# The nz weight steps placed between the steps of the hf products in a two-layer attention, recurrence and convolution kernel

## What was changed

The 16 nz steps leave their place behind `hi1` and stand one by one behind the hf steps; the last three stand together between the two steps of `hf7`. Being inside `hi0`..`hi1`, they get their low part from GpSimd. All work that was counted in steps from the hf heads is now counted in steps other than nz (`plus`), so it stays at the same hf or hi step. The nz products have bank 3 to themselves, the hf products share the other three. The sigmoid of `nz0` comes at the head step of `hf4`, that of `nz1` at the head step of `hf7`, ahead of the head's own sigmoids; VectorE multiplies it there with nz into `stage`, and the attention output is multiplied with `stage` near the end of `hi1`. The weights on the host are laid out in the new order.

```diff
-    + [(f"hf{h}", "keys") for h in range(HEADS)] + [("hi1", "values")] + [(n, "tokens") for n in ("nz0", "nz1", "hz0", "hz1")]
+    + [(f"hf{h}", "keys") for h in range(HEADS)] + [("hi1", "values")] + [(n, "tokens") for n in ("hz0", "hz1")]
...
+BETWEEN = {(f"hf{h}", part): [("nz0", 2 * h + part)] for h in range(NT) for part in range(2)}
+BETWEEN |= {(f"hf{h}", part): [("nz1", 2 * (h - NT) + part - 1)] for h in range(NT, 7) for part in range(2) if (h, part) != (NT, 0)}
+BETWEEN |= {("hf7", 0): [("nz1", part) for part in (5, 6, 7)]}
...
+        for part in range(KINDS[kind]):
+            work.append((name, kind, part))
+            work += [(n, "tokens", at) for n, at in BETWEEN.get((name, part), ())]
...
+        elif name[:2] == "hf":
+            banks[name] = ((int(name[2]) + 1) % (NT - 1),)
...
+    banks |= {"nz0": (NT - 1,), "nz1": (NT - 1,)}
...
-ON_POOL = [FIRST["hi0"] <= i < FIRST["nz0"] or any(i - FIRST[f"ple{l}"] in (5, 7) for l in range(2)) for i in range(STEPS)]
+ON_POOL = [FIRST["hi0"] <= i <= LAST["hi1"] or any(i - FIRST[f"ple{l}"] in (5, 7) for l in range(2)) for i in range(STEPS)]
...
+PACED = [i for i, (name, _, _) in enumerate(WORK) if name[:2] != "nz"]
+
+
+def plus(t, n):
+
+    return PACED[PACED.index(t) + n]
...
-DECAY_AT = [at + (1 if h < HEADS - 1 else 2) for h, at in enumerate(HEAD_AT)]
+DECAY_AT = [plus(at, 1 if h < HEADS - 1 else 2) for h, at in enumerate(HEAD_AT)]
...
-TURNS |= {f"y{j}": LAST[n] + 2 for j, n in enumerate(("nz0", "nz1", "hz0", "hz1"))}
+TURNS |= {"y0": LAST["hi1"] + 2, "y1": LAST["hi1"] + 5, "y2": LAST["hz0"] + 2, "y3": LAST["hz1"] + 2}
...
                     if t == HEAD_AT[h]:
                         name = f"hf{h}"
                         act.wait_ge(*gemm_done(t))
+                        if h in (NT, HEADS - 1):
+                            j = h // (HEADS - 1)
+                            act.wait_ge(*turned(f"hq{j}"))
+                            f(stage[j][:, :], g(f"nz{j}"), ACT.Sigmoid).then_inc(S("z_sg"), 1)
...
+                    if t == HEAD_AT[h] and h in (NT, HEADS - 1):
+                        j = h // (HEADS - 1)
+                        dve.wait_ge(S("z_sg"), j + 1)
+                        tt(stage[j][:, :], stage[j][:, :], g(f"nz{j}"), ALU.mult).then_inc(S("nz_silu"), 1)
...
+                    if j < 2 and t == LAST["hi1"] - 2 + j:
+                        dve.wait_ge(S("pv_taken"), UNITS)
+                        dve.wait_ge(S("nz_silu"), j + 1)
+                        tt(y, y, stage[j][:, :], ALU.mult).then_inc(S("y_ready"), 1)
```

More of the change, by code:

```diff
@@ L82 @@
     + [(f"out1_{c}", "tokens") for c in range(NB)] + [("ple1", "ple")] + [(f"gate1_{c}", "tokens") for c in range(NB)])
+BETWEEN = {(f"hf{h}", part): [("nz0", 2 * h + part)] for h in range(NT) for part in range(2)}
+BETWEEN |= {(f"hf{h}", part): [("nz1", 2 * (h - NT) + part - 1)] for h in range(NT, 7) for part in range(2) if (h, part) != (NT, 0)}
+BETWEEN |= {("hf7", 0): [("nz1", part) for part in (5, 6, 7)]}
 def laid_out():
-    first, last, work, banks, before, user = {}, {}, [], {}, {}, [None] * NT
+    work, banks, before, user = [], {}, {}, [None] * NT
     turn = 0
     for name, kind in NAMES:
-        first[name] = len(work)
-        work += [(name, kind, part) for part in range(KINDS[kind])]
-        last[name] = len(work) - 1
+        for part in range(KINDS[kind]):
+            work.append((name, kind, part))
+            work += [(n, "tokens", at) for n, at in BETWEEN.get((name, part), ())]
         if kind in ("values", "ple"):
@@ L98, in laid_out @@
             turn += 1
+    banks |= {"nz0": (NT - 1,), "nz1": (NT - 1,)}
+    work[1], work[2] = work[2], work[1]
+    first, last = {}, {}
+    for i, (name, kind, part) in enumerate(work):
+        first.setdefault(name, i)
+        last[name] = i
+    for name in sorted(first, key=lambda n: first[n]):
         for n, b in enumerate(banks[name]):
@@ L101, in laid_out @@
             user[b] = name, n
-    work[1], work[2] = work[2], work[1]
-    first["kc1"], last["kc0"] = 1, 2
     return first, last, work, banks, before
@@ L121 @@
 CMP_SCORES_AT = GATES_AT + 2
-UNIT_AT = [FIRST["hi0"] + 1 + u for u in range(UNITS)]
+PACED = [i for i, (name, _, _) in enumerate(WORK) if name[:2] != "nz"]
+def plus(t, n):
+    return PACED[PACED.index(t) + n]
+UNIT_AT = [plus(FIRST["hi0"], 1 + u) for u in range(UNITS)]
 HEAD_AT = [LAST[f"hf{h}"] for h in range(HEADS)]
-DECAY_AT = [at + (1 if h < HEADS - 1 else 2) for h, at in enumerate(HEAD_AT)]
-KP_AT = [at + (2 if h < HEADS - 2 else 3) for h, at in enumerate(HEAD_AT)]
-SUMS_AT = [at + 3 if h < NT else LAST["hi1"] + 1 + 3 * (h - NT) for h, at in enumerate(HEAD_AT)]
+DECAY_AT = [plus(at, 1 if h < HEADS - 1 else 2) for h, at in enumerate(HEAD_AT)]
+KP_AT = [plus(at, 2 if h < HEADS - 2 else 3) for h, at in enumerate(HEAD_AT)]
+SUMS_AT = [plus(at, 3) if h < NT else LAST["hi1"] + 1 + 3 * (h - NT) for h, at in enumerate(HEAD_AT)]
 BATCHES = HEADS // NT
-BATCH_AT = [[HEAD_AT[3] + n for n in (4, 5, 7, 10, 11, 12)],
-            [HEAD_AT[7] + n for n in (3, 4, 5, 8)] + [SUMS_AT[7] + n for n in (2, 3)]]
+BATCH_AT = [[plus(HEAD_AT[3], n) for n in (4, 5, 7, 10, 11, 12)],
+            [plus(HEAD_AT[7], n) for n in (3, 4, 5, 8)] + [SUMS_AT[7] + n for n in (2, 3)]]
 TURNS = {f"q{j}": LAST[f"nq{j}"] + 1 for j in range(2)}
@@ L135 @@
 TURNS |= {"cmp": CMP_SCORES_AT + 3}
-TURNS |= {f"p{u}": UNIT_AT[u] + 1 for u in range(UNITS)}
-TURNS |= {f"y{j}": LAST[n] + 2 for j, n in enumerate(("nz0", "nz1", "hz0", "hz1"))}
+TURNS |= {f"p{u}": plus(UNIT_AT[u], 1) for u in range(UNITS)}
+TURNS |= {"y0": LAST["hi1"] + 2, "y1": LAST["hi1"] + 5, "y2": LAST["hz0"] + 2, "y3": LAST["hz1"] + 2}
 for _l in range(2):
@@ L181, in emptied @@
         "kc": ("blk_taken", 0), "vc": ("blk_taken", 2), "w1k": ("hidden_copied", 0), "w1v": ("hidden_copied", 1), "ks": ("k_ready", 0),
-        "kw": ("k_ready", 2), "nq": ("q_staged", 0), "hq": ("hq_staged", 0), "hf": ("f_taken", 0), "nz": ("y_ready", 0), "hz": ("y_ready", 2),
+        "kw": ("k_ready", 2), "nq": ("q_staged", 0), "hq": ("hq_staged", 0), "hf": ("f_taken", 0), "nz": ("nz_silu", 0), "hz": ("y_ready", 2),
         "b": ("b_sg", 0), "a": ("u_ready", 0), "z": ("z_staged", 0)}[kind]
@@ L605, in attention @@
                     gr = h // HPG
-                    if t == UNIT_AT[u] + 2:
+                    if t == plus(UNIT_AT[u], 2):
                         pe.wait_ge(S("probT_ready"), u + 1)
@@ L655, in recurrence @@
                 for b in range(BATCHES):
-                    if t == BATCH_AT[b][1] + 2:
+                    if t == plus(BATCH_AT[b][1], 2):
                         pe.wait_ge(S("near_ready"), b + 1)
@@ L670, in recurrence @@
                         last.then_inc(S("near_done"), 1)
-                    if t == BATCH_AT[b][2] + 2:
+                    if t == plus(BATCH_AT[b][2], 2):
                         pe.wait_ge(S("level_ready"), (b + 1) * len(HALVES))
@@ L887, in branch_outputs @@
             def branch_outputs(t):
-                for j, name in enumerate(("nz0", "nz1", "hz0", "hz1")):
-                    if t == LAST[name]:
+                for j in range(NB):
+                    if t == LAST[f"hz{j % 2}"] and j >= 2:
                         act.wait_ge(*gemm_done(t))
-                        if j >= 2:
-                            act.wait_ge(S("y_ready"), j - 1)
-                        f(stage[j % 2][:, :], g(name), ACT.Sigmoid).then_inc(S("z_sg"), 1)
+                        act.wait_ge(S("y_ready"), j - 1)
+                        f(stage[j % 2][:, :], g(f"hz{j - 2}"), ACT.Sigmoid).then_inc(S("z_sg"), 1)
                     if t == TURNS[f"y{j}"]:
@@ L1292, in branch_outputs @@
             def branch_outputs(t):
-                for j, name in enumerate(("nz0", "nz1", "hz0", "hz1")):
+                for j in range(NB):
                     y = part(y_tok, j, BLK)
[L1295 to L1299, removed]
+                    name = f"hz{j - 2}"
+                    if j < 2 and t == LAST["hi1"] - 2 + j:
+                        dve.wait_ge(S("pv_taken"), UNITS)
+                        dve.wait_ge(S("nz_silu"), j + 1)
+                        tt(y, y, stage[j][:, :], ALU.mult).then_inc(S("y_ready"), 1)
+                    if j >= 2 and t == LAST[name] + (1 if name == "hz1" else 0):
+                        dve.wait_ge(S("o_taken"), j - 1)
                         dve.wait_ge(S("z_sg"), j + 1)
@@ L1487 @@
     ple, gate = np.asarray(ple_w), np.asarray(ple_gate_w)
+    hf, nz = key_steps(w["hf"]), row_steps(w["nz"])
+    between = np.stack([{"hf": hf, "nz": nz}[name[:2]][KINDS[kind] * int(name[2]) + n]
+                        for name, kind, n in WORK[FIRST["hf0"]:LAST["hf7"] + 1]])
     wall = np.concatenate([
@@ L1490 @@
         key_steps(w["kw"]), w1_steps(ev_cmp_w1_v), row_steps(w["nq"]), row_steps(np.concatenate([w["vs"], w["vw"]], axis=1)),
```

(2 more changed lines are left out.)

## The program it belongs to

```python
parts = jnp.split(x @ w_in, np.cumsum(EVEN_SPLITS)[:-1].tolist(), axis=-1)
nq, kc, vc, ks, vs, kw, vw, ng, nz, hq, hf, hi, hz = parts
a = _nsa(nq, kc, vc, ks, vs, kw, vw, ng, ...)          # attention, 8 heads
f = lbh + (1.0 - lbh) * jax.nn.sigmoid(hf)
k = (1.0 - lbh) * jax.nn.sigmoid(-hf)
o = _hgrn2(hq, k, jnp.log(f), hi)                      # recurrence, 8 heads
o = normed(o) * hg_norm
y = jnp.concatenate([a * jax.nn.silu(nz), o * jax.nn.silu(hz)], axis=-1)
return y @ w_out
```

## Baseline

| what | value |
|---|---|
| time, median of 3 runs | 930.33 us (928.96 to 931.27) |
| the profiled execution's own time | 927.77 us |
| its span on the slowest core | 925.7 us (cores: 915.4 to 925.7) |
| busy share of the span | TensorE 92%, VectorE 67%, ScalarE 53%, GpSimd 11% |
| chain that ended last | PE 47%, DVE 24%, DMA 18%, ACT 6%, issue 4% |
| high part of a step on ScalarE (L758) | 1,057 ns, 302 times |
| low part of a step on VectorE (L1017) | 1,266 ns, 266 times |
| low part of a step on GpSimd (L454) | 2,407 ns, 36 times |

### One profiled run, no edit

The page is one execution under the profiler, slowest core; times in us unless marked ns, Lnnn a source line. Parts: engine busy times, 40 slices in busy tenths (PEclk is TensorE's granted clock), DMA queues, the critical chain, the costliest instruction groups (busy, mean ns, idle before and its releaser), DMA issues.

```text
span 925.7 us, 10344 instructions; the slowest of 8 cores (915.4 to 925.7 us)
## 1 busy us (share of the span) xinstructions
PE 847.2 (92%) x3888; PEld 635.2 (69%) x3888; DVE 617.0 (67%) x803; ACT 488.0 (53%) x614; POOL 97.8 (11%) x44
## 2 busy tenths in 40 slices
PE   8999999999999999899898898989878877799897
PEld 5788878777887888678776665767545532376575
DVE  5635472371225566777688888887789886488886
ACT  5424573283335767664586675876333312566575
POOL 0000000015223232341000202000000000200200
PEclk9999999999999999989999999999999999999899
DMA  8835494285221121122489998999969779999895
GB/s 264 299 97 162 146 334 131 91 273 159 69 69 65 50 69 69 68 88 96 141 285 311 324 327 269 309 332 319 295 192 279 217 252 331 324 309 322 267 289 198
DMA packets 54233, 196.56 MB, mean 212 GB/s; under 512 B 6052, under 2 KB 6436, under 8 KB 54052
## 3 DMA queue, kind: packets, MB, share of 16 engines
q1 hardware_dynamic: 54184, 195.91, 65.9%
HBM read 195.36 MB, written 0.52 MB: 212 GB/s over the span
## 4 chain that ended last, share of the span: by engine, by line
PE 47%; DVE 24%; DMA 18%; ACT 6%; issue 4%; SPq 1%; POOL 0%; ACTq 0%; DVEq 0%
PE G L468 39%; DMA w_raw<-wall_in 18%; DVE w_parts L1017 11%; ACT w_parts L758 4%; PE pv L468 3%; DVE conv L1396 3%; DVE products L1394 3%; PE turn_scores L563 2%; PE turn_scores L468 2%; DVE RES L1360 1%; DVE stats L1347 1%; PE side L468 1%; SPq L413 1%; DVE RES L1345 1%; DVE RES L1362 0%
## 5 line engine op out<-in xcount | busy, mean ns | idle before, releaser
L758 ACT ACTIVATE w_parts<-w_raw 128x1024 fp32r<-128x1024 f32 x302 | 315.9, 1057 | 201.4 <-DMA w_raw<-wall_in 109.8
L1017 DVE TENSOR_TENSOR w_parts<-w_raw,w_parts 128x1024 fp32r<-128x1024 f32 x266 | 330.1, 1266 | 127.1 <-ACT w_parts L758 125.1
L468 PE MATMUL G<-w_parts,a_hi 128*128 128x512 f32 x696 | 233.6, 418 | 27.8 <-DVE w_parts L1017 27.6
L468 PE MATMUL G<-w_parts,x_hi 128*128 128x512 f32 x640 | 204.7, 401 | 10.5 <-DVE w_parts L1017 4.8
L468 PEld LDWEIGHTS G<-w_parts,a_hi 128*128 128x128 f32 x696 | 131.5, 195 | 77.3 <-DVE w_parts L1017 48.0
L468 PE MATMUL G<-x_hi,w_parts 128*128 128x512 f32 x512 | 165.0, 398 | 2.8 <-DVE x_lo L1022 2.2
L468 PEld LDWEIGHTS G<-w_parts,x_hi 128*128 128x128 f32 x640 | 119.0, 190 | 40.5 <-DVE w_parts L1017 7.1
L468 PE MATMUL G<-w_parts,a_lo 128*128 128x512 f32 x348 | 141.5, 407 | 0.0
L454 POOL TENSOR_TENSOR w_parts<-w_raw,w_parts 128x1024 fp32r<-128x1024 f32 x36 | 86.4, 2407 | 456.0 <-ACT w_parts L758 456.0
L468 PE MATMUL G<-w_parts,x_lo 128*128 128x512 f32 x320 | 125.9, 393 | 0.0
L468 PEld LDWEIGHTS G<-x_hi,w_parts 128*128 128x128 f32 x512 | 96.8, 189 | 25.4 <-issue 4.2
(11 more groups left out here) (218 smaller groups left out, 653.1 us busy)
## 6 DMA issues: line engine op xcount, KB each, us to landing
w_raw<-wall_in SPq DMA_DIRECT2D x360, 512.0 KB, 6.6
x_raw_a<-xT_in SPq DMA_DIRECT2D x4, 512.0 KB, 9.6
x_raw_b<-xT_in SPq DMA_DIRECT2D x4, 512.0 KB, 14.7
XQ<-xq_in SPq DMA_DIRECT2D x1, 1024.0 KB, 9.7
par<-par_in SPq DMA_DIRECT2D x1, 653.0 KB, 17.2
out<-XQ SPq DMA_DIRECT2D x4, 128.0 KB, 4.1
p_raw<-pT_in SPq DMA_DIRECT2D x1, 256.0 KB, 6.4
ng_raw<-ng_in SPq DMA_DIRECT2D x1, 192.0 KB, 9.8
```

The costliest lines, as they stand in the source:

```text
L468: return pe.matmul(o, l, r, start=start, stop=stop)
L758: f(w_at(w_hi, i % SPLIT, 0, W_COLS), w_at(w_raw, i % RAW, 0, W_COLS), ACT.Copy).then_inc(S("w_hi"), 1)
L1017: tt(w_at(w_lo, i % SPLIT, 0, W_COLS), w_at(w_raw, i % RAW, 0, W_COLS), w_at(w_hi, i % SPLIT, 0, W_COLS).bitcast(F), ALU.subtract).then_in ...
```

## Timing with the edit

Change in run time: +0.88%.

| | kernel before | changed kernel |
|---|---|---|
| median of 5 runs | 931.27 us (928.96 to 932.7) | 939.6 us (936.98 to 942.2) |
| ratio | 1 | 1.0088, 95% interval 1.0061 to 1.0116 |
| profiled execution, own time | 927.77 us | 938.12 us |
| its span (slowest core) | 925.7 us | 936.3 us |

The change makes the kernel slower, by 0.0088 x 931.3 = 8.2 us. It was forecast as 4 us faster. Ratios and medians in this document are those of the runs outside the chip's second, slower state.

The account below looks back on a forecast made before the run. Several engines were taken to limit each other in the nz and hz stages, TensorE among the hf heads. 930.3 + 21.8 (matmuls) + 1.5 (net waits) - 27 (saved stage) = 926.6 us, range 915 to 937 us.

Parts of the forecast that it names:

- What limits the place where the steps go: Among the hf heads TensorE is the limit: busy all 83 us of the first stretch, 38.24 of 43 us of the second.
- The cost of the matmuls, 21.8 us: Among the hf steps: the matmuls are moved, not removed, so 16 nz steps of 6 matmuls add 21.8 us.
- The saving of 27 us behind hi1: Behind hi1 the 64 us of nz and hz stages become one of 37 us, 1 us of it hz's own gating.
- several engines that limit each other: In the old nz and hz stages (36 and 28 us), VectorE was busy for 30.39 and 24.29 us, DMA queues at 0.67 and 0.93.
- The net of the waits, 1.5 us: Between the hf heads, TensorE's new waits for parts, less idle time filled by nz steps, add 1.5 us.
- the short look-ahead: In later heads, splits issued three steps ahead, counting short nz steps, make TensorE wait for parts, up to 11 us.
- its upper figure: The most that TensorE's waits for parts between the heads may add up to: 11 us.
- the 2.4 us that a low part takes on GpSimd: In later heads GpSimd needs another 2.4 us for the low part, beyond ScalarE's 9.5 us between two splits.
- The strongest way to the other side: Full 11 us of waits, only 4.8 us filled, slower hz stage: 935.3 us; slower by over 0.3% had chance 0.26.
- net of 6.2 us: Between the heads, in the slower case: the full 11 us of waits with only 4.8 us of idle time filled.
- 4 us for a slower hz stage: Behind hi1, in the slower case: a hz stage slower than nz was adds 4 us, left out of the 27 us.

## Afterwards

### Why the prediction was wrong

The main cause of the slowdown: among the hf steps the 16 nz steps cost 33.8 us, and behind hi1 they gave back 25.5 us. Of the 33.8 us, 21.8 are the matmuls themselves and 12.0 are losses around them. The matmuls alone would have left a gain of 3.7 us; the losses turned it into a slowdown of 8.3 us.

**What limits the place where the steps go: right.** The prediction said that it is TensorE. TensorE had 4.8 us of idle time in the whole hf stretch (first hf step to the end of the first hi1 step), so moved matmuls had to lengthen it.

**The cost of the matmuls, 21.8 us: right.** With the subtractions for the nz low parts left out, the first four heads took 92.8 us instead of 81.9, that is 8 steps of 1.36 us and nothing else.

**The saving of 27 us behind hi1: nearly right in size.** It is 25.5 us, and the same to 0.1 us in every variant with all nz steps moved. The prediction took it from several engines that limit each other there. The windows show little of that: TensorE was idle for 6.8 of the 105.8 us, and is for 5.7 of the 80.3 us now. What was saved beyond the matmuls lies mostly in its granted clock, 0.98 before and 1.00 now.

**The net of the waits, 1.5 us: this step failed.** It was said that the short look-ahead (a part is split three steps ahead) might add up to 11 us of waits, and that the nz steps would fill at most the 4.8 us that TensorE idled there; a net of 1.5 us was taken without a working. Measured are 12.0 us. The 4.8 us were filled, as all three waits of before are gone, but 11.0 us of new waits came (median core), a net of 6.2 us. The other 5.8 us are matmuls that ran at a lower granted clock, 0.96 instead of 0.99 over the stretch, a cost that the prediction put at nothing. That the new waits are as long as its upper figure is luck, as the look-ahead was the least of their causes. Removing the causes one by one accounts for 10.1 of the 12.0 us:

- The subtractions that GpSimd does for the nz steps, 5.3 us. Leaving them out alone shortened the stretch from 163.9 to 158.6 us, and leaving them out where the silu of nz0 came earlier and the high parts were split four steps ahead, from 159.1 to 153.9 us. In the changed kernel TensorE hardly waited for these low parts themselves, 0.2 us on six cores and nothing on two; with silu and order changed it did, up to 3.3 us at once. But VectorE is held beside them: seven products that take 2.48 us without the nz subtractions took 4.65 to 4.68 us, ScalarE's exponentials waited 2.2 us longer for them, and the next high parts stand behind the exponentials. On six cores the second step of hf7 also waited 1.0 us for a low part behind those of three nz steps. Keeping GpSimd busy for each nz step, with a subtraction that TensorE does not wait for, gave 161.0 us: in that one run its occupation alone costs 2.4 us. The prediction named the 2.4 us that a low part takes on GpSimd, but neither that VectorE is held meanwhile nor the queue.
- The hand-over of bank 3, 3.7 us. Both nz products use one bank, and the silu (sigmoid and product) that empties it was placed behind the head step of hf4, so TensorE stood 3.4 us and then ran at a lower clock. With that silu one hf step earlier the stretch fell from 163.9 to 160.2 us. The prediction did not look at the bank at all.
- The order of ScalarE, 1.1 us by itself. With the silu early, splitting four steps ahead of everything else took off only another 1.1 us. Splitting early at the heads alone moved the wait to the next step and, without the early silu, cost 2.0 us more. The look-ahead was the reason that the prediction gave for waits, and it is real, but lengthening it did little while GpSimd's low parts came behind it.

With the nz subtractions left out and the other two mended, the stretch is 153.9 us. The last 2.0 us above 130.1 + 21.8 us were not traced to a cause; on six cores they lie in TensorE's busy time, at a granted clock of 0.98 and with an idle time of 4.2 to 5.0 us, and on two in an idle time of 6.3 us, at a granted clock of 1.00. The strongest way to the other side that the prediction named, 935.3 us, went the right way. Its net of 6.2 us is that of the waits alone, and of its 4 us for a slower hz stage 1.5 came; it had no term for the slower matmuls, and the measured 939.6 us lies above the range.

Where the losses lie was tested too. With nz0 alone moved, among the first four heads, the ratio to the kernel before was 1.0016 (0.9978 to 1.0055), and the stages say 2.4 us more instead of 8.3. Beyond its matmuls this half lost 5.3 us and the other half 6.7 us, so the later heads are not the whole cause. The change also left the hf products three banks instead of four; no run varied that, and in the changed kernel TensorE shows no wait for it. Doing the nz low parts on VectorE instead made the stretch 169.4 us, worse than the change itself, at a ratio of 1.0129 (1.0062 to 1.0195).

### What to carry to other kernels

When work is moved off a crowded stage into one whose main engine is already full, the gain is only the difference of two large numbers (here 25.5 minus 21.8 us), and every wait that the new neighbours bring comes off it. A look-ahead counted in steps shrinks when short steps are put between long ones; price it in microseconds against the whole path of a part (copy, subtraction, what stands ahead of them in program order). Ask of every buffer or bank that changes hands when its last reader is due, and of every helper engine whom its further work will hold. Removing one wait may only show the next, so compare a stage from end to end.

### What the runs showed of the hardware

A VectorE operation with two inputs in the on-chip buffer took 0.41 to 0.43 us alone and 2.5 to 2.6 us while GpSimd subtracted without a pause, and the trace shows the longer time as busy time, not as a wait. The Trainium skill, "SBUF — State Buffer", section "SBUF: two separate sides", says that VectorE and GpSimd share a pair of ports as an exclusive lock: a VectorE operation with two inputs there and a GpSimd operation that reads there block each other, and the one that starts first holds the pair for its whole instruction. The trace agrees: four ring products of 2.51 to 2.63 us each stand beside six subtractions of 15.56 us together, 2.59 us each, and the next product takes 0.41 us.

The same wait can leave TensorE's clock as it was or lower it. In the changed kernel all 8 cores waited 3.50 to 3.51 us for the low part of the second step of hf6. Behind it six of them ran single matmuls of 0.63 us, and two of 0.39 to 0.40 us; here core 0, then core 7:

```profile
396.62 0.80 PE L488 MATMUL G<-x_hi,w_parts 128*128 128x512 f32 x1 [3.51 <-POOL w_parts L474]
397.21 0.63 PE L488 MATMUL G<-x_lo,w_parts 128*128 128x512 f32 x1
```

```profile
394.58 0.50 PE L488 MATMUL G<-x_hi,w_parts 128*128 128x512 f32 x1 [3.50 <-POOL w_parts L474]
394.92 0.40 PE L488 MATMUL G<-x_lo,w_parts 128*128 128x512 f32 x1
```

From this matmul to the next wait the granted clock was 0.75 on core 0, part of it at 1.2 GHz instead of 2.4, and 1.00 on core 7. So a wait costs its own length, and sometimes slower matmuls behind it. Here the next wait took most of that back, 1.57 us on core 0 and 4.28 us on core 7, and the stretch is 163.6 us on both.
